# Turning x and the softmax probabilities on TensorE instead of by DMA in the projection and attention stage of a decoder layer

**Profile.** One profiled execution on the slowest core, in us unless ns is written; L12 is line 12 of the kernel. 1 busy time (PEld: TensorE's weight loads), 2 busy tenths in 40 slices (PEclk: granted clock), 3 DMA queues, 4 the chain that ended last, 5 costly groups with the idle time before them and its releaser, 6 DMA issues. The chain is left out here.

```text
span 1555.4 us, 24275 instructions; the slowest of 8 cores (1533.0 to 1555.4 us)
## 1 busy us (share of the span) xinstructions
PE 1143.3 (74%) x6838; PEld 548.5 (35%) x6838; DVE 693.0 (45%) x1389; ACT 544.5 (35%) x1179; POOL 436.9 (28%) x680
## 2 busy tenths in 40 slices
PE   1557787777773563239595959639999999999997
PEld 0224453222221332214242424324444444444443
DVE  0234444666764311002434242524666666636655
ACT  0113332343332222023535253524555555522111
POOL 1323333343433652121515142332222222100000
PEclk9778989889886785569797978868999999999999
DMA  9998764555664999896302020015665644123331
GB/s 160 146 157 169 160 158 114 104 107 107 106 109 90 126 139 150 106 209 103 108 1 95 14 75 15 28 44 56 82 78 64 77 42 41 15 69 118 117 115 67
DMA packets 277170, 149.38 MB, mean 96 GB/s; under 512 B 198022, under 2 KB 258674, under 8 KB 276978
## 3 DMA queue, kind: packets, MB, share of 16 engines
q0 software_dynamic: 111120, 64.70, 31.1%
q1 hardware_dynamic: 165922, 83.14, 24.2%
HBM read 141.09 MB, written 28.10 MB: 109 GB/s over the span
## 5 line engine op out<-in xcount | busy, mean ns | idle before, releaser
L1564 PE MATMUL psum<-arena 128*128 128x512 bf16 (+1 forms) x1760 | 316.6, 343 | 0.0
L582 PE MATMUL psum<-arena 128*128 128x512 bf16 (+3 forms) x952 | 237.3, 393 | 57.3 <-DMA arena<-arena 41.1
L1564 PEld LDWEIGHTS psum<-arena 128*128 128x128 bf16 x1760 | 148.6, 98 | 167.9 <-issue 3.0
L1581 PE MATMUL psum<-arena 128*128 128x512 bf16 (+1 forms) x748 | 164.8, 383 | 4.3 <-DVE arena L1661 3.3
L582 PEld LDWEIGHTS psum<-arena 128*128 128x128 bf16 (+1 forms) x952 | 99.3, 121 | 143.5 <-issue 105.5
L1673 DVE SCALAR_TENSOR_TENSOR arena<-arena 128x512 f32<-128x512 f32 x88 | 66.2, 752 | 128.0 <-ACT arena L1636 119.1
L1387 DVE TENSOR_TENSOR arena<-psum,arena 128x512 f32<-128x512 f32 (+1 forms) x80 | 44.6, 594 | 164.9 <-PE psum L1285 154.6
L1581 PEld LDWEIGHTS psum<-arena 128*128 128x128 bf16 (+1 forms) x748 | 74.1, 99 | 94.0 <-issue 8.7
L637 PE MATMUL psum<-arena 128*128 128x65 bf16 (+1 forms) x548 | 32.2, 202 | 101.1 <-DMA arena<-arena 93.3
L777 DVE TENSOR_REDUCE arena<-psum 128x2 f32<-128x512 f32 (+1 forms) x160 | 90.3, 605 | 32.4 <-PE psum L610 31.9
L710 DVE TENSOR_TENSOR arena<-psum,arena 128x512 f32<-128x512 f32 (+3 forms) x85 | 51.9, 610 | 116.7 <-PE psum L582 103.6
(11 more groups left out here) (195 smaller groups left out, 1629.9 us busy)
## 6 DMA issues: line engine op xcount, KB each, us to landing
arena<-cb POOLq DMA_DIRECT2D x64, 256.0 KB, 13.3
arena<-wup POOLq DMA_DIRECT2D x44, 256.0 KB, 5.1
arena<-xp SPq DMA_DIRECT2D x16, 512.0 KB, 3.9
h_scr<-arena POOLq DMA_DIRECT2D x16, 512.0 KB, 3.0
arena<-h_scr SPq DMA_DIRECT2D x16, 512.0 KB, 4.3
y_p<-arena SPq DMA_DIRECT2D x16, 512.0 KB, 2.9
arena<-wdn POOLq DMA_DIRECT2D x11, 512.0 KB, 7.8
cb_p<-arena SPq DMA_DIRECT2D x21, 256.0 KB, 2.5
```

Of the source, the lines that this page charges most:

```text
L582: ins = pe.matmul(bank((0, 1, 6)[pc["i"] % 3], pc["n"], 0, 0, pc["ntok"]), pc["x"](kc), pc["W"][:, kc, pc["c0"]:pc["c0"] + pc["n"]], start ...
L1564: ins = pe.matmul(bank(2 * (c % 4) + part, TT_), wu[j % 3][:, kc, part * 128:(part + 1) * 128], hTv[:, kc, t0:t0 + TT_], start=(kc == 0), ...
L1581: ins = pe.matmul(bank(b0 + hf, 512, 0, 0, n), gT[:, j, s0:s0 + n], Wd[:, j, hf * 512:(hf + 1) * 512], start=(j == 0), stop=(j == NJ - 1))
```

**Starting point.**

| | before |
|---|---|
| time, median of 3 runs | 1558.22 us (1553.38 to 1662.63) |
| profiled execution, its own time | 1556.94 us |
| its span, slowest core | 1555.4 us (the eight: 1533.0 to 1555.4) |
| PE / DVE / ACT / POOL busy | 74% / 45% / 35% / 28% |
| granted TensorE clock, slowest core | 0.862 of full |
| DMA queues: software, hardware | 31.1% and 24.2% of 16 engines' span |

**Task.**

```python
qa, ka, va, qb, kb, vb, ga, gb = _project(x, w_in)      # x: 2048 x 1024 for each core
qa, ka, qb, kb = _rope(qa, pos), _rope(ka, pos), _rope(qb, pos), _rope(kb, pos)
# branch A: window 128, 8 query heads on 2 key heads, learned sinks
s = _band_scores(qa.reshape(n, t, A_KV_HEADS, A_GROUP, HEAD_DIM), ka, A_WINDOW)
oa = _band_values(_sink_softmax(s, _sink_logits(sink_a)), va).reshape(n, t, A_Q)
# branch B: (window, dilation) = (128, 1), (512, 4), (2048, 16), 4 heads each
for g, (win, dil) in enumerate(B_DIL):
    qg, kg, vg = (_stride_split(z[:, :, hs], dil) for z in (qb, kb, vb))
    p, lse = _softmax_lse(_band_scores(qg[:, :, :, None], kg, win // dil))
    outs.append(_stride_merge(_band_values(p, vg)[:, :, :, 0], n, dil)); lses.append(...)
ob = _combine_groups(outs, lses)    # sum over the 3 groups of softmax(lse) * out
# then: gates, output projections, LayerNorm, gated ConvFFN, LayerNorm
```

**Patch.** TensorE now transposes x (8 blocks of 128x128 for each 128 tokens) and the probabilities (4 or 8 blocks for each pair) against the identity into PSUM, and one ScalarE copy brings each result into SBUF. Queries, keys and outputs are still turned by DMA. PSUM bank 6 holds the turned probabilities, so the projections rotate over two banks instead of three. The turned x is a piece in the same rotation, four of them ahead of the loop and 13 in steps 0 to 12. The third group's values with their denominators (a column of ones) are copied raw to SBUF, and GpSimd weights all three groups and adds them.

```diff
+    def turn_piece(tb, step):
+        pieces.append(dict(step=step, tb=tb, rope_n=0, v=True, kout=None, vout=(), ring=None))
+    for tb in range(4):
+        turn_piece(tb, -1)
     for i in range(32):
...
+        if i <= NB - 4:
+            turn_piece(4 + i, i)
...
         @block.sync
-            def turn_x(tb):
-                n = 128 if tb < NB else NTS
-                sp.wait_ge(d_xs[tb % 4], 16 * (tb // 4 + 1))
-                sp.dma_start_transpose(out=xT[:, 0:8, tb * 128:tb * 128 + n], in_=xst[tb % 4][0:n, 0, :]).then_inc(d_xt[tb % 4], 16)
...
-                pr = pair_at.get(s - 1)
-                if pr:
-                    i, nk = pr["i"], pr["nk"]
-                    sp.wait_ge(a_ex, 2 * i + 2)
-                    if i >= 3:
-                        sp.wait_ge(p_pv, i - 2)
-                    sp.dma_start_transpose(out=PTt[i % 3][:, 0:4 * nk, :], in_=P[i % 3][:, 0:4 * nk, :].rearrange("p a b -> p (a b)")).then_inc(d_pt[i % 3], 16)
...
         @block.gpsimd
-                    pool.wait_ge(d_xt[tb % 4], 16 * (tb // 4))
+                    pool.wait_ge(p_pj, x_piece[tb - 4] + 1)
...
+                pr = g0_at(s - 4)
+                if pr:
...
+                    pool.tensor_tensor(out=Um[:, :, :].rearrange("p g (h d) -> p g h d", h=4), in0=mrg_of(j)[:, :, 0:260].rearrange("p g (h d) -> p g h d", h=4)[:, :, :, 0:64],
+                                       in1=c3[b][:, :, :].unsqueeze(3).to_broadcast([128, 3, 4, 64]), op=MUL).then_inc(o_um, 1)
+                    pool.wait_ge(o_um, j + 1)
+                    pool.tensor_tensor(out=Us[:, 0, :], in0=Um[:, 0, :], in1=Um[:, 1, :], op=ADD).then_inc(o_us, 1)
...
+                    pool.tensor_tensor(out=Ob[(i - 32) % 6][:, 0, :], in0=Us[:, 0, :], in1=Um[:, 2, :], op=ADD).then_inc(o_ob, 1)
...
         @block.tensor
-                    if pc["i"] >= 3:
-                        pe.wait_ge(v_rp, n_rp[pc["i"] - 2])
-                        pe.wait_ge(a_v, n_v[pc["i"] - 2])
+                    pe.wait_ge(a_v, n_v[x_piece[pc["xneed"]] + 1])
+                    if pc["i"] >= 2:
+                        pe.wait_ge(v_rp, n_rp[pc["i"] - 1])
+                        pe.wait_ge(a_v, n_v[pc["i"] - 1])
                 for kc in range(k0, k1):
-                    ins = pe.matmul(bank((0, 1, 6)[pc["i"] % 3], pc["n"], 0, 0, pc["ntok"]), pc["x"](kc), pc["W"][:, kc, pc["c0"]:pc["c0"] + pc["n"]],
+                    ins = pe.matmul(bank(pc["i"] % 2, pc["n"], 0, 0, pc["ntok"]), pc["x"](kc), pc["W"][:, kc, pc["c0"]:pc["c0"] + pc["n"]],
                                     start=(kc == 0), stop=(kc == 7))
...
+            def turn_x(pc):
...
+                for c in range(8):
+                    ins = pe.transpose(bank_bf(pc["i"] % 2)[:, c * 128:c * 128 + n], xst[tb % 4][0:n, 0, c * 128:(c + 1) * 128], idb[0:n, 0:n])
+                ins.then_inc(p_pj, 1)
...
+                pr = pair_at.get(s - 2)
+                if pr:
+                    i, nk = pr["i"], pr["nk"]
+                    pe.wait_ge(a_ex, 2 * i + 2)
+                    if i:
+                        pe.wait_ge(a_pt, i)
+                    for q in range(4 * nk):
+                        ins = pe.transpose(bank_bf(6)[:, q * 128:(q + 1) * 128], P[i % 2][:, q, :], idb[:, :])
+                    ins.then_inc(p_tp, 1)
                 if at_step[s]:
                     project(at_step[s][0], 0, 4 if half_way else 8)
...
-                    pe.wait_ge(d_pt[i % 3], 16 * (i // 3 + 1))
+                    pe.wait_ge(a_pt, i + 1)
...
         @block.scalar
+            def put_x(pc):
+                n, tb = (128 if pc["tb"] < NB else NTS), pc["tb"]
+                act.wait_ge(p_pj, pc["i"] + 1)
+                act.copy(out=xT[:, 0:8, tb * 128:tb * 128 + n], in_=bank_bf(pc["i"] % 2).rearrange("p (a b) -> p a b", b=128)[:, :, 0:n]).then_inc(a_v, 1)
...
+                pr = pair_at.get(s - 2)
+                if pr:
...
+                    act.copy(out=PTt[i % 2][:, 0:4 * nk, :].rearrange("p a b -> p (a b)"), in_=bank_bf(6)[:, 0:512 * nk]).then_inc(a_pt, 1)
...
         @block.vector
+                if pr and pr["g"] == "0":
+                    dve.wait_ge(p_pv, pr["i"] + 1)
+                    dve.tensor_copy(out=mrg_of(pr["job"])[:, 2, 0:260], in_=bank(7, 260)).then_inc(v_u0, 1)
...
-                    dve.tensor_tensor(out=Ob[(i - 32) % 6][:, 0, :], in0=t0[j % 2][:, 0, :], in1=Us[j % 2][:, 0, :], op=ADD).then_inc(v_ob, 1)
...
-                    dve.tensor_tensor(out=head4(t0[j % 2][:, 0, :]), in0=out4()[:, :, 0:64],
-                                      in1=c3[j % 2][:, 2, :].unsqueeze(2).to_broadcast([128, 4, 64]), op=MUL).then_inc(v_t0, 1)
```

More of the change, by code:

```diff
@@ L191, in proj_attn @@
     kst = [A.alloc([1, 512], F32) for _ in range(3)]
-    P = [A.alloc([8, 128], BF16) for _ in range(3)]
-    PTt = [A.alloc([8, 128], BF16) for _ in range(3)]
+    P = [A.alloc([8, 128], BF16) for _ in range(2)]
+    PTt = [A.alloc([8, 128], BF16) for _ in range(2)]
     row = [A.alloc([1, 264], F32) for _ in range(6)]
-    mrg = [A.alloc([3, 264], F32) for _ in range(2)]
+    mrg = [A.alloc([3, 264], F32) for _ in range(3)]
     stA = A.alloc([4, 2, 4], F32)
-    Um = A.alloc([2, 256], F32)
-    Us = [A.alloc([1, 256], F32) for _ in range(2)]
-    t0 = [A.alloc([1, 256], F32) for _ in range(2)]
+    Um = A.alloc([3, 256], F32)
+    Us = A.alloc([1, 256], F32)
     Ob = [A.alloc([1, 256], BF16) for _ in range(6)]
@@ L271, in proj_attn @@
         pc["i"] = p_
-    at_step = [[pc for pc in pieces if pc["step"] == s] for s in range(NSTEP)]
+    at_step = [[pc for pc in pieces if pc["step"] == s and "tb" not in pc] for s in range(NSTEP)]
+    turns = {s: [pc for pc in pieces if pc["step"] == s and "tb" in pc] for s in range(-1, NSTEP)}
+    x_piece = {pc["tb"]: pc["i"] for pc in pieces if "tb" in pc}
     roped = [pc for pc in pieces if pc["rope_n"]]
@@ L375, in negm, with mrg_of @@
             return row[pr["i"] % 6][:, 0, 260:264]
[L376 to L379 removed]
+        return mrg[pr["job"] % 3][:, 2, 260:264] if pr["g"] == "0" else stA[:, pr["job"] % 4, pr["a"], :]
     def rope_of(ti, n):
         return ropeS[0:n, 0, :] if ti < 0 else ropeD[(ti // 4) % 3][0:n, ti % 4, :]
[L385 to L387 removed]
+    def mrg_of(j):
+        return mrg[j % 3]
     g0_at = lambda s: pair_at[s] if s in pair_at and pair_at[s]["g"] == "0" else None
@@ L408, in _ @@
             sp.dma_start(out=ropeD[2][:, :, :], in_=rope_in[:, rope_row(2):rope_row(2) + 4, :]).then_inc(d_rope[2], 16)
-            def turn_x(tb):
-                n = 128 if tb < NB else NTS
-                sp.wait_ge(d_xs[tb % 4], 16 * (tb // 4 + 1))
-                sp.dma_start_transpose(out=xT[:, 0:8, tb * 128:tb * 128 + n], in_=xst[tb % 4][0:n, 0, :]).then_inc(d_xt[tb % 4], 16)
             def merge_load(j):
-                if j >= 2:
-                    sp.wait_ge(o_um, j - 1)
+                if j >= 3:
+                    sp.wait_ge(o_um, j - 2)
                 for g in range(2):
-                    sp.dma_start(out=mrg[j % 2][:, g, :], in_=K.g_scr[g][j * 128:(j + 1) * 128, :]).then_inc(d_mrg[j % 2], 16)
-            for tb in range(4):
-                turn_x(tb)
+                    sp.dma_start(out=mrg_of(j)[:, g, :], in_=K.g_scr[g][j * 128:(j + 1) * 128, :]).then_inc(d_mrg[j % 3], 16)
             for s in range(NSTEP):
-                if s <= 12:
-                    turn_x(4 + s)
                 for pc in roped:
@@ L464, in _ @@
                         sp.wait_ge(d_row[q], 16 * len(range(q, 32, 6)))
[L465 to L469, removed]
+                    for j in range(3):
+                        merge_load(j)
+                j = (s - STEP_N - 10) // 3
+                if (s - STEP_N - 10) % 3 == 0 and 0 <= j < NB - 3:
+                    merge_load(j + 3)
             for q in range(6):
@@ L557, in _ @@
                     pool.tensor_tensor(out=Ds[b][:, 0, :], in0=Ds[b][:, 0, :], in1=wd3[b][:, 2, :], op=ADD).then_inc(o_D, 1)
+                for pc in at_step[s]:
+                    if pc["rope_n"]:
+                        rot(pc, s)
+                pr = g0_at(s - 4)
+                if pr:
+                    j, i = pr["job"], pr["i"]
+                    b = j % 2
+                    pool.wait_ge(v_rD, j + 1)
+                    pool.tensor_tensor(out=c3[b][:, :, :], in0=w3[b][:, :, :], in1=Ds[b][:, 0, :].unsqueeze(1).to_broadcast([128, 3, 4]), op=MUL).then_inc(o_c, 1)
+                    pool.wait_ge(o_c, j + 1)
+                    if j >= 1:
+                        pool.wait_ge(o_ob, j)
+                    pool.tensor_tensor(out=Um[:, :, :].rearrange("p g (h d) -> p g h d", h=4), in0=mrg_of(j)[:, :, 0:260].rearrange("p g (h d) -> p g h d", h=4)[:, :, :, 0:64],
+                                       in1=c3[b][:, :, :].unsqueeze(3).to_broadcast([128, 3, 4, 64]), op=MUL).then_inc(o_um, 1)
+                    pool.wait_ge(o_um, j + 1)
```

(70 more changed lines are left out.)

62 lines of the change are left out of this document (15 added, 47 removed).

**Forecast.** No engine was taken as full: DMA engines bound the first 150 us, later TensorE led, waiting for turned probabilities. Minus 30 early, minus 65 plus 30 later, about 65 us off: 1495 us, range 1460 to 1540.

**Effect.** Run time went down by 5.7%.

The changed kernel takes 1468.58 us (median of 4 runs, 1466.55 to 1471.02) against 1559.79 us of the kernel before in the same comparison: ratio 0.9429, 95% interval 0.9393 to 0.9465. That is 91 us less; the prediction said 63 less.

A forecast was written before the change was run, and what follows sets the result against it.

The forecast's parts named there:

- The early 30 us: First 150 us of the first stage: a quarter less DMA work takes off 25 to 35 us, x loading sooner.
- Minus 65 plus 30 later: First stage after 150 us: about 65 of 93.3 us waiting for turned probabilities go, 30 us of TensorE transposes come.
- ScalarE under 35 of 50 us: First stage: ScalarE, busy 21 us in 50, gets a copy of 1.0 us a pair and stays under 35.
- under half: First stage: GpSimd's busy time stays under half.
- a few us: First stage: two projection banks instead of three cost a few us where three pieces share a step.
- Nothing in the other stages: Behind the first stage: the change acts in the first stage alone, so no time changes there.
- The way to the slower side: First stage: VectorE and ScalarE chained over two banks, TensorE waits as before and pays 40 us; about 1595 us; slower 0.08.

**Why the prediction was right, and which term was mis-sized.**

The forecast of faster and its range (1495 us, 1460 to 1540) held at 1468.6 us. The forecast gain was 63 us and the measured one 91.

**Main cause.** The 91 us hang on taking the turn of the probabilities off the DMA queue. With that turn alone put back the kernel took 1560.5 us, 91.9 us more, at a ratio of 0.9996 (0.9965 to 1.0027) to the kernel before, though x was still turned by TensorE and the merge was on GpSimd. There TensorE waited 118.4 us ahead of the value products and ran at a clock of 0.83 from 300 to 350 us. What this move would bring without the rest of the change was not measured; with x alone back on the DMA queue the change still brought 60 us (1499.3 us).

**The early 30 us: right in size.** The prediction took 25 to 35 us off the first 150 us, since the turns of x and of the probabilities were over half of the turns on the hardware queue (17 and 12 of 44). By the ninth dilated pair the kernel after is 30.1 us ahead (141.1 to 111.0 us), and with the turns of x alone put back it took 1499.3 us, 30.8 us more. What wasn't foreseen is that this gain doesn't last by itself. With x on TensorE but the probabilities on the DMA queue the dilated part ended 18.2 us sooner than before, the loop over the undilated blocks took 235.2 instead of 219.8 us, and the stage ended where it had (511.6 against 511.8 us).

**"Minus 65 plus 30 later": the step that was mis-sized.** It gave 35 us off behind the first 150 us, for 65 us of waits gone and 30 us of new work on TensorE; 59.9 us were measured (90.0 less 30.1). Behind the ninth dilated pair TensorE's idle time fell by 56.0 us, from 110.8 to 54.8, near the 65. Its busy time didn't rise by 30 us; it fell by 3.9, from 259.9 to 256.0. So the mis-sized term is the 30 us. The transposes themselves took more than that, 40.3 us in their rows: over the stage 85 ns of busy time each (46.6 us for 548), where the value products that priced them took 59 ns (32.2 us for 548) for 65 columns instead of 128. But the old instructions shrank, in their rows from 287.7 to 255.0 us (projections, masks, scores and value products), while the granted clock of this part rose from 0.85 to 0.95, and neighbouring groups overlap a little more. The prediction had no term for that.

Over the whole stage the account is the same: idle time from 186.4 to 94.5 us, busy time from 325.4 to 327.3 us, together minus 90.0. The stage was also longer than the 480 us that the prediction gave it (511.8 us).

**The clock is a consequence and not a cause of its own.** With 548 unread transposes put into the gaps of the kernel before, the clock rose from 0.84 to 0.97 and from 0.90 to 1.00 in two stretches of 50 us (0.84 to 0.89 over the stage) and the projections shortened from 237.3 to 224.4 us, yet the time stayed (0.998, 0.9944 to 1.0016). How much of the shorter old work reaches the end in the kernel after was not measured by itself.

**The turn cost more than TensorE's wait for it.** The prediction priced the turn by that wait and by its share of the DMA engines, and didn't look at SyncE, whose issuing summed to 43.1 of 50 us before. With the changed kernel still issuing the turns into a tile that nobody reads, 51.7 of the 91.9 us came back, and TensorE waited 34.8 instead of 13.2 us for turned queries and keys. Two DMAs of 2 KB a pair at the same place of the list, without a wait for the last one, cost 20 us. So some 20 us are the places in SyncE's in-order list and 40 us are what came back only when TensorE had to wait for the turn (91.9 less 51.7). The 31 us between stay unresolved: they hold the traffic and the longer issue of real turns, but also up to 29.0 us in which that experiment's SyncE waited for its own last turn. Copies by GpSimd meant to test traffic alone stalled GpSimd for 117.8 us and say nothing on it.

**ScalarE under 35 of 50 us: nearly.** It is at 33.65 of 50 us from 300 to 350 us and at 35.22 from 100 to 150. Its copy of 1.0 us a pair was well taken (1015 ns for the large form). The new path isn't free: TensorE waits 29.4 us for exponentials ahead of the transposes and 5.9 us for the copies.

**GpSimd "under half": missed, without harm that a run shows.** It is at 28.08 of 50 us from 300 to 350 us, where it was at 20.40, with the merge now its work and the steps following faster.

**Two banks "a few us": not contradicted, not isolated.** The projections wait 6.7 us in all, 4.8 of it for the copies of x.

**The merge: left out of the sum, and it had a share.** With the merge as before the kernel took 1479.9 us, 11 us more (17 by the ratios), and its undilated loop 199.0 instead of 186.4 us.

**Nothing in the other stages: nearly.** Behind the first stage 4 us were given back (1047.7 against 1043.6 us).

**The way to the slower side didn't come about.** It had TensorE wait for ScalarE's copies as long as it had for DMA, which would have given about 1595 us. TensorE did wait for ScalarE, some 40 us in all (29.4 + 5.9 + 4.8), but that replaced 93.3 us ahead of the value products and 54.2 us ahead of projections and scores (41.1 + 13.1), of which 34.9 us remain as waits for x and turned queries (21.7 + 13.2).

**What to carry to other kernels.**

Look at the issuing engine as at any other: sum its rows over a stretch, and where it issues DMA turns of 1.2 us back to back, count a turn by its place in the list as well as by who waits for it. Then ask whether a later part of the stage will give an early gain back: here x on TensorE was worth 31 us with the probabilities moved, and without that 18 us at the end of the dilated part and nothing at the end of the stage. The Trainium skill (VectorE: DVE Perf Modes, "Rules for kernel authors") advises TensorE for a 128x128 turn where the result may go to PSUM; the traces agree, with 0.61 us for eight back-to-back blocks and a copy of 1.0 us against 3.1 us for a DMA turn of the probabilities to land.

When a wait of TensorE is removed, price its old instructions at the clock of a stretch without gaps too: rows that summed to 357 us became 315 us here. And take an engine's busy time from one view of the whole engine: the rows of its groups sum to 374.9 us after, where it was busy for 327.3.

**What was not expected of the hardware.**

- 46.5 us of added transposes in the gaps of the kernel before cost no time at all and raised the granted clock to 0.97 and 1.00 in two stretches of 50 us.
- Two DMAs of 2 KB a pair, 160 in all, cost 20 us on a SyncE list that was already three quarters full.
- A plain copy of 256 KB within SBUF on GpSimd's queue takes 4.4 us to land, and a kernel in which GpSimd waited for its own last one once a pair took 103 us longer.
